# Two engines ask for the expert weights: ScalarE for the places of w1 and w3, SP for those of w2

### What does this kernel compute?

```python
def hier_moe_block(x, norm_g, w_rg, b_rg, w_re, b_re, w1, w3, w2):
    ...                                   # xn = rms_norm(x); combine: the weights of 2 of 32 experts per token
    hid = jax.nn.silu(jnp.einsum("nd,edf->nef", xn, w1)) * jnp.einsum("nd,edf->nef", xn, w3)
    hid = hid * combine.astype(hid.dtype)[:, :, None]
    y = jnp.einsum("nef,efd->nd", hid, w2)      # w1, w3: 32 x 1024 x 256, w2: 32 x 256 x 1024
    return x + y.reshape(bsz, s, d)
```

### What does the change do?

A unit whose place holds a w1 or w3 is now asked for by ScalarE, on ScalarE's own queue, right behind its copy of h, which comes after that w1 and w3 have been used. A unit whose place holds a w2 is asked for by SP as before. As 21 is odd, a place holds different kinds in turn; what counts is the kind that is leaving.

```diff
+    def next_in_place(n):
+
+        return ring_units[turn[n] + RING] if n in turn and turn[n] + RING < len(ring_units) else None
...
         with sp.Fori(0, rounds) as r:
             for i in range(RING, len(ring_units)):
-                sp.wait_ge(unit_used, used[ring_units[i - RING]])
-                load_unit(sp, ring_units[i])
+                if order[ring_units[i - RING]][0] == "w2":
+                    sp.wait_ge(unit_used, used[ring_units[i - RING]])
+                    load_unit(sp, ring_units[i])
...
                     A(t.h[:, :], ps_h, ACT.Copy).then_inc(h_copied, 1)
+                    for of in (n, n + 1):
+                        if next_in_place(of) is not None:
+                            load_unit(act, next_in_place(of))
```

### What did one profiled run look like?

How to read it: one execution, slowest core, us unless ns; L and a number is a source line. 1 busy time by engine, 2 the same in 40 slices (tenths; PEclk the granted TensorE clock), 3 DMA queues, 4 the chain that set the end, 5 groups by cost and what they waited for, 6 DMA issues and landing times.

```text
span 980.9 us, 19029 instructions
## 1 busy us (share of the span) xinstructions
PE 935.6 (95%) x7984; PEld 754.3 (77%) x7984; DVE 482.8 (49%) x894; ACT 419.6 (43%) x645; POOL 29.0 (3%) x52
## 2 busy tenths in 40 slices
PE   8999999999999999977899999999999999998876
PEld 8898899999986566544598988999998766565543
DVE  7465875477934222212273669655687422232111
ACT  7465654656542222111275565564755422121111
POOL 1010000000000000000010110000000000000000
PEclk9999999999999999999999999999999999999979
DMA  8735555558899999999976264536769999999995
GB/s 287 278 128 172 170 181 171 188 190 306 289 385 412 426 426 425 426 425 427 386 232 216 87 216 160 190 129 215 268 247 349 387 407 426 425 426 426 426 427 207
DMA packets 86311, 293.36 MB, mean 299 GB/s; under 512 B 17040, under 2 KB 17104, under 8 KB 61904
## 3 DMA queue, kind: packets, MB, share of 16 engines
q1 hardware_dynamic: 86224, 292.12, 76.9%
HBM read 291.05 MB, written 1.05 MB: 298 GB/s over the span
## 4 chain that ended last, share of the span: by engine, by line
PE 77%; DMA 14%; DVE 4%; ACT 3%; issue 1%; SPq 0%; ACTq 0%; DVEq 0%
PE ps_a L888 10%; PE ps_a L890 10%; PE ps_a L889 10%; PE ps_b L1222 9%; DMA unit_over_gates<-in_w_dram 5%; PE ps_a L872 4%; PE ps_a L874 4%; PE ps_a L873 4%; PE ps_b L1243 4%; PE ps_b L1170 4%; DMA units_over_splits<-in_w_dram 3%; DMA units_over_merged<-in_w_dram 3%; DMA units_over_xnT<-in_w_dram 3%; PE ps_b L1332 2%; PE ps_a L1292 2%; PE ps_b L1104 1%
## 5 line engine op out<-in xcount | busy, mean ns | idle before, releaser
L1648 DVE TENSOR_TENSOR w_low<-weight_ring,w_high 128x1024 fp32r<-128x1024 f32 x167 | 201.4, 1230 | 88.0 <-ACT w_high L1363 87.4
L1363 ACT ACTIVATE w_high<-weight_ring 128x1024 fp32r<-128x1024 f32 x166 | 173.8, 1057 | 150.8 <-PE ps_a L890 106.5
L888 PE MATMUL ps_a<-xnT_high,w_high 128*128 128x256 f32 x704 | 201.7, 286 | 0.1
L890 PE MATMUL ps_a<-xnT_high,w_low 128*128 128x256 f32 x704 | 199.1, 283 | 0.0
L889 PE MATMUL ps_a<-xnT_low,w_high 128*128 128x256 f32 x704 | 199.1, 283 | 0.0
L888 PEld LDWEIGHTS ps_a<-xnT_high,w_high 128*128 128x128 f32 x704 | 135.0, 192 | 2.5 <-issue 2.4
L889 PEld LDWEIGHTS ps_a<-xnT_low,w_high 128*128 128x128 f32 x704 | 135.1, 192 | 0.5 <-issue 0.5
L890 PEld LDWEIGHTS ps_a<-xnT_high,w_low 128*128 128x128 f32 x704 | 135.0, 192 | 0.0
L1573 ACT ACTIVATE h<-ps_b 128x256 f32<-128x256 f32 x64 | 24.5, 383 | 145.6 <-PE ps_b L1222 145.6
L2029 DVE TENSOR_TENSOR y_lo<-ps_b,y_hi 128x512 fp32r<-128x512 f32 x30 | 20.8, 692 | 104.5 <-ACT y_hi L1605 104.5
L1332 PEld LDWEIGHTS ps_b<-fold_two_matrices,h 128*128 128x128 f32 x256 | 35.0, 196 | 37.9 <-issue 33.7
(11 more groups left out here) (381 smaller groups left out, 1734.3 us busy)
## 6 DMA issues: line engine op xcount, KB each, us to landing
weight_ring<-in_w_in_dram SPq DMA_DIRECT2D x62, 1024.0 KB, 5.1
units_over_splits<-in_w_dram SPq DMA_DIRECT2D x48, 1024.0 KB, 23.5
units_over_attention<-in_w_dram SPq DMA_DIRECT2D x40, 1024.0 KB, 22.5
weight_ring<-in_w_dram SPq DMA_DIRECT2D x24, 1024.0 KB, 20.6
units_over_xnT<-in_w_dram SPq DMA_DIRECT2D x20, 1024.0 KB, 22.3
units_over_merged<-in_w_dram SPq DMA_DIRECT2D x16, 1024.0 KB, 25.1
weight_ring<-in_w_branch_dram SPq DMA_DIRECT2D x12, 1024.0 KB, 5.3
unit_from_layer_begin<-in_w_dram SPq DMA_DIRECT2D x10, 1024.0 KB, 20.5
```

What stands on the lines that cost most here:

```text
L888: mm(dst, wh, xh, start=row == 0 and s % 2 == 0, stop=False, skip_group_check=True)
L890: last = mm(dst, wl, xh, start=False, stop=row == rows - 1, skip_group_check=True)
L1363: A(mix_buf(whi, i), mix_raw(i), ACT.Copy).then_inc(hi_ready, 1)
L1648: v.tensor_tensor(mix_buf(wlo, i), mix_raw(i), mix_buf(whi, i).bitcast(F32), ALU.subtract).then_inc(lo_ready, 1)
```

### How fast was the old version?

| | us |
|---|---|
| median of 3 runs (lowest to highest) | 981.29 (979.84 to 981.38) |
| the profiled execution's own time | 982.57 |
| its span | 980.9 |
| PE busy in the span | 935.6 |
| DVE busy | 482.8 |
| ACT busy | 419.6 |
| the one queue of weight transfers, share of 16 DMA engines | 76.9% |

### What was expected?

It took the transfers to set the expert loop's pace, with ScalarE's standing in requests leaving TensorE more to do at their end. Expert 31 coming 10.5 us later in both layers made +21 us: 1002 us, range 983 to 1020.

### What happened to the run time?

Slower: a run takes 2.5% more time than it did.

The kernel became slower: 1005.62 us (median of 4 runs, 1005.34 to 1006.11) against 981.34 us for the kernel before in the same comparison, ratio 1.0252 with a 95% interval of 1.0239 to 1.0264.

The account below looks back on a forecast made before the run.

Parts of the forecast that it names:

- No DMA time to win: In the expert loop, transfers set the pace at 425 GB/s, share 1.01, leaving next to no idle DMA time to win.
- ScalarE stands in its full queue: After its copy of h, ScalarE stands in requests (2.10 us full, 0.33 with room), so hidden products come late for TensorE.
- The sum: Each layer's end: last ScalarE request about 944 us, plus 14 units in 27 us; expert 31 at 971, 10.5 us later.
- 24 us from h of expert 25: Late in the layer: assumed depth of ScalarE's full queue, putting its last request 24 us before the transfers end.
- The end of the transfers, 968.3 us: In the second layer, transfers end at the same time as before: 950 + 31 x 252 / 426 = 968.3 us.
- the case in which the time came out at 978 us: Expert loop: ScalarE's queue never fills, requests cost 0.33 us hidden, w2 units overtake; about 978 us; faster given 0.11.

### Why was the prediction right, and what it missed?

The forecast was slower by 21 us, 1002 us, and the kernel takes 1005.6 us. The main cause is the one that it named: ScalarE, which has work on the chain, stands in requests to a full queue, and TensorE, with its units already landed, waits for what ScalarE has not done. 70 of the 180 us of the second layer's loop went into ScalarE's 49 requests, up to some 10 us at a time. In the two loops together TensorE was idle for 45.4 us, all of it in waits for ScalarE or VectorE and none for a unit (a 1 MB weight matrix); before the change it was idle for 29.8 us, mostly waiting for units. That is 15.6 us more. Another 5.9 us are TensorE's own work, which took longer at a lower granted clock (mean of the first loop 0.94 against 0.98, of the second 0.94 against 0.96). Both together are 21.5 of the 22.7 us between the two profiled executions.

**No DMA time to win: right.** The engines moved 425 to 427 GB/s before and after, and the last unit of the second layer landed 182.7 to 184.2 us after the loop's start in six kernels that took from 981 to 1016 us. None of these changes how fast the units come; the difference is in how much TensorE has left to do when the last has come. Before, h of expert 31 (ScalarE's copy of TensorE's sums for the last expert) came 6.1 us ahead of the last landing; after, 10.6 us behind it. The Trainium skill, page "DMA: Bandwidth & Descriptors", section "Issuing engines are not separate DMA queues", says that DMAs issued from several engines end up on the same 16 engines and that only the issuing sequencer's time is saved. The rate agrees, 425 GB/s from one queue and from two; the saving does not show here, since the time only went from an idle engine to a busy one.

**ScalarE stands in its full queue: right.** A request costs 0.33 us with room in the queue; after the change two took 9.30 us together and the last two 10.44 us. With all requests on ScalarE, and so all units in one queue and in order, the kernel took 1016.5 us: the stand is enough to make it slow, without any split. Moved behind the SiLU, the same requests cost nearly as much (1000.3 us): what counts is that the engine is held, not before which step. With the engines exchanged, so that ScalarE had the short queue and did not stand, the kernel took 995.0 us.

**The sum: right in total, by luck in its parts.** It put 10.5 us on each layer. By the copy of h of expert 31, counted from the loop's start, the layers lost 6.4 and 15.2 us. Most of the difference lies in the last two requests, which held ScalarE for 1.84 us in the first layer and for 10.44 in the second. The sum took 24 us from h of expert 25, with ScalarE's last requests right behind it, to the end of the transfers; in the second layer the last unit landed 29 us after ScalarE went into its last requests and 19 after it came out. So h of expert 25 came 6 us earlier than forecast (153.6 us after the loop's start, not 159.5), and from there expert 31 was 37.7 us away and not 27, because the sum held no stand between them: 27.3 us are left of it once ScalarE is free. These two errors partly cancel, and the two layers lie on either side of 10.5 us. The end of the transfers, 968.3 us, was worked out from a stretch that also held some 2.5 us of output stores; the last unit landed at 968.7 us all the same.

**What the forecast missed: the split costs by itself when ScalarE does not stand.** It named overtaking only in the case in which the time came out at 978 us, with ScalarE's queue never full, as if that were harmless. That case was run by exchanging the engines: no request took ScalarE more than 0.51 us, and the kernel took 995.0 us, 14.4 us more than before. H of expert 15 was on time (76.2 us after the loop's start, as before), that of expert 25 was 13.3 us late. The queue with a third of the units landed them in 12 us, the other in 27 (medians over one group of places), and single ones in 39. Units that are needed a whole turn of the 21 places later come early and take the bandwidth from those that TensorE waits for. With ScalarE asking for every other unit, so that both queues were equally long, h of expert 25 was back at 137.9 us against 137.0, and the kernel at 990.3 us; without the one long stand at the last request, at 986.4. The Trainium skill, page "DMA: Bandwidth & Descriptors", section "Queues, rings and completion order", says that each DMA engine takes turns between the queues that have work, a packet at a time. The landings agree: a queue with few requests is served fast however late its data is needed.

**Setting ScalarE free earlier gives little back.** The sum priced a unit at 1.93 us of TensorE's work against 2.46 for its transfer, so TensorE could make up time once ScalarE was free. With the last eight of ScalarE's requests of each layer given to SP, the kernel took 1006.6 us. By those prices eight units give back only 8 x 0.53 = 4.2 us a layer; the second layer's expert 31 came 3.5 us earlier, and the first layer's 9.3 us later. There TensorE waited for units in ScalarE's queue that took 43 to 44 us to land, while one that SP asked for later took 13; that the sharing of the engines is why fits these landings, but was not isolated.

The two costs do not add up: all by ScalarE costs 35.6 us, the split alone 14.4, and the change, which has both, 24.3. In the change the standing holds TensorE behind the landings, so units that land late delay nothing; taking the stand away wins 10.6 us and no more because TensorE then waits for those units. Whether the split also makes ScalarE's stands longer (up to 10.5 us a request, against 7.4 with all on its one queue) was not isolated. An even split with the last request by SP wins back 18.7 of the 24.3 us; the last 5.6 us were not traced to a cause, and a small cost of the second queue or of ScalarE's short requests is not excluded for them.

### What carries over to other kernels?

When the transfers are the limit, the engine that asks for them will spend their time in its requests: let it be one that has nothing else to do, and read the time in a late request in the timeline before moving it. Before a cost that one experiment shows is charged to a change, look in the change's own trace whether anything waited for it there. Two queues are served side by side, so a stream that must land in the order of use belongs on one queue, or is dealt out evenly; a queue with fewer requests gets its data early at the cost of the other. When bandwidth stays the same and the time does not, look at how much work is left when the last transfer lands.

### What did the runs show of the hardware?

A full queue does not let requests in one by one at the pace of the landings: with two queues a single request held ScalarE for 10.18 us (with the last eight requests on SP), while those right behind it took 1.92 and 2.12 us and later ones 0.34, as if room came in larger pieces. On one queue, all by ScalarE, the longest was 7.4 us, and most late ones took 2.1 us; before the change, too, SP stood 2.10 us in most late requests and 6.2 to 8.1 in some.
